# Per-tile order in the last output pieces of the first block and in the last down-projection of a two-block transformer kernel

### What is the reference?

```python
# first block, its end
y = concat(ya, yb) @ w_out                    # 2048 x 2048
h = x + rmsnorm(y, post_norm_g)
# second block, its start and its end
z = rms_norm(h, norm_mix) @ w_in_2            # 2048 x 8192
...
x = x + (silu(g @ w_gate) * (g @ w_up)) @ w_down   # g = rms_norm(x, norm_ffn); 5632 x 2048
return rms_norm(x, norm_final)
```

### What does the change do?

In the fourth output block of the first block, the last two pieces run as one unit, all 12 matmuls of tile 0 before the 12 of tile 1, and a semaphore tells when tile 0 is complete. Squares, sum, reciprocal root and the first 512 columns of the residual are done tile by tile. On VectorE `post_scale` of that block and the low part of piece 2 of the next block now come behind them. The first transposes are ordered by tile as well, and the hi and lo parts of the first group are signalled k step by k step.

In the last down-projection the weights of all eight pieces are kept (four of them in the memory of `hboth`), tile 0 runs through all four column chunks into the four score and auxiliary banks, and then tile 1 into the `acc` banks. Add, gain, squares, root, scaling and stores follow tile by tile; VectorE scales two chunks of a tile and SyncE stores them, ScalarE scales the other two and issues their stores itself.

```diff
-OUT_V = ((0, 0), (0, 1), (0, 2), (0, 3), (1, 0))
-OUT_S = ((1, 1), (1, 2), (1, 3))
+OUT_V = ((0, 1), (0, 1))
+OUT_S = ((2, 3), (2, 3))
...
+        late_hi = place("late_hi", [P, 4, 2, CW], F32R, at=o_h)
+        late_lo = place("late_lo", [P, 4, 2, CW], F32R, at=o_h + 16384)
...
 # TensorE, fourth output block of the first block
+                    if c == 3 and j == 6:
+                        pe.wait_ge(lo_ready, g + 2)
+                        pieces_by_tile(acc[n % 2], y_stat, (g % 4, (g + 1) % 4), 12)
+                        break
...
 # TensorE, last down-projection
-                piece(j % 4, j % 2 == 0, j % 2 == 1, acc[(U_TAIL + m) % 2], f_stat(1), 2 * (j % 2))
+            for i in range(TT):
+                if i:
+                    pe.wait_ge(down_added, 4 * last)
+                for j in range(8):
+                    if i == 0:
+                        pe.wait_ge(lo_ready, 8 * (Q_TAIL + 2) + j + 1)
+                    o = last_banks[i][j // 2]
+                    for k in range(2):
...
+                    if j % 2 == 1:
+                        done.then_inc(tile_done, 1)
...
 # ScalarE, high parts of the last block
+                if isinstance(q, int) and q == Q_TAIL + 2:
+                    act.wait_ge(piece_used, 8 * (Q_TAIL + 1) + (0 if j < 4 else j + 1))
+                    nc.scalar.activation(late_slot(whi, late_hi, j), raw[...], ACT.Copy).then_inc(hi_ready, 1)
+                    return
...
 # ScalarE, between the blocks and at the end
+                    if c == 0 and j == 2:
+                        y_squares(act, b - 1)
                     split(b, j)
                     attention_early(8 * b + j)
                     if c == 0 and j == 2:
-                        y_squares(act, b - 1)
                         stat_group(G_H1)
...
+                for n, c in enumerate(OUT_S[i]):
+                    o = outb[:, i, c * CW:(c + 1) * CW]
+                    nc.scalar.activation(o, o, ACT.Copy, scale=r4[:, i:i + 1]).then_inc(out_act, 1)
+                    act.wait_ge(out_act, 2 * i + n + 1)
+                    act.dma_start(out[0, i * P:(i + 1) * P, c * CW:(c + 1) * CW], o).then_inc(out_done, 16)
...
 # VectorE, between the blocks
+                    if c == 0 and j == 2:
+                        dve.wait_ge(post_scaled, 3)
+                        for i in range(TT):
+                            total(ssy[:, i, :], rp[:, i:i + 1], yvar, ysq, 7 + i)
+                            dve.wait_ge(yrstd, i + 1)
+                            h1_chunk(0, CW // 2, (i,))
+                            h1_chunk(CW // 2, CW, (i,))
+                        post_scale(b - 1)
+                        dve.wait_ge(post_scaled, 4)
                     split(b, j)
                     attention_early(8 * b + j)
                     if c == 0 and j == 2:
-                        post_scale(b - 1)
-                        dve.wait_ge(post_scaled, 4)
-                        dve.wait_ge(yrstd, 1)
-                        h1_chunk(0, CW // 2)
-                        h1_chunk(CW // 2, CW)
                         stat_group(G_H1)
...
 # VectorE, at the end (the adds, gains and scalings of before are gone)
+            for i in range(TT):
+                for m in range(4):
+                    last_add(i, m)
+                finish_tile(i)
...
 # GpSimd
-            rsqrt(rp).then_inc(yrstd, 1)
+            for i in range(TT):
+                pool.wait_ge(yvar, i + 1)
+                rsqrt(rp[:, i:i + 1]).then_inc(yrstd, 1)
...
-            rsqrt(r4).then_inc(last_rstd, 1)
+            for i in range(TT):
+                pool.wait_ge(last_var, i + 1)
+                rsqrt(r4[:, i:i + 1]).then_inc(last_rstd, 1)
```

More of the change, by code:

```diff
@@ L130 @@
 LATE.update({Q_WO2 + 1 + c: G_H2 + 2 * c for c in range(4)})
-OUT_V = ((0, 0), (0, 1), (0, 2), (0, 3), (1, 0))
-OUT_S = ((1, 1), (1, 2), (1, 3))
-OUT_ORDER = (("V", 0), ("S", 0), ("V", 1), ("V", 2), ("S", 1), ("V", 3), ("V", 4), ("S", 2))
+OUT_V = ((0, 1), (0, 1))
+OUT_S = ((2, 3), (2, 3))
 def dims(ap, *free):
@@ L330, in build @@
         gate_b_sum, a_sum, b_sum = sem("gate_b_sum"), sem("a_sum"), sem("b_sum")
+        y_tile0, h1_first_hi, h1_first_lo = sem("y_tile0"), sem("h1_first_hi"), sem("h1_first_lo")
+        tile_done = sem("tile_done")
         h2_added, h2sq, h2var, h2rstd = sem("h2_added"), sem("h2sq"), sem("h2var"), sem("h2rstd")
@@ L334, in build @@
         ff_gate_sum, ff_up_sum = sem("ff_gate_sum"), sem("ff_up_sum")
-        down_added, half_added = sem("down_added"), sem("half_added")
+        down_added = sem("down_added")
         last_sq, last_var, last_rstd, out_ready = sem("last_sq"), sem("last_var"), sem("last_rstd"), sem("out_ready")
-        out_gained, out_last = sem("out_gained"), sem("out_last")
+        out_gained, out_act = sem("out_gained"), sem("out_act")
         dve_steps, pool_steps, act_steps = sem("dve_steps"), sem("pool_steps"), sem("act_steps")
@@ L410, in stat_home, with late_slot, y_squares @@
             return hhi[:, k:k + 2, :], hlo[:, k:k + 2, :], 32 + k
-        def y_squares(act, b):
-            act.wait_ge(piece_used, 8 * b + 8)
+        last_banks = [[aux[0], aux[1], sbank[0], sbank[1]], [acc[0][0], acc[0][1], acc[1][0], acc[1][1]]]
+        def late_slot(w, late, j):
+            return late[:, j] if j < 4 else w[:, j - 4]
+        def y_squares(act, b, tiles=range(TT)):
             c = b - Q_WOUT
-            for i in range(TT):
+            for i in tiles:
+                if c == 3 and i == 0:
+                    act.wait_ge(y_tile0, 1)
+                else:
+                    act.wait_ge(piece_used, 8 * b + 8)
                 if c or i:
@@ L479, in aux_used, with pieces_by_tile @@
                 uses[0] += 1
+            def pieces_by_tile(banks, stat, slots, kt0):
+                for i in range(TT):
+                    for n, slot in enumerate(slots):
+                        for k in range(2):
+                            hi, lo = whi[:, slot, k, :], wlo[:, slot, k, :]
+                            sh, sl = stat(kt0 + 2 * n + k, i)
+                            nc.tensor.matmul(banks[i][:], sh, hi, start=False, stop=False)
+                            nc.tensor.matmul(banks[i][:], sh, lo, start=False, stop=False)
+                            done = nc.tensor.matmul(banks[i][:], sl, hi, start=False, stop=n == len(slots) - 1 and k == 1)
+                        if i == 1:
+                            done.then_inc(piece_used, 1)
+                    if i == 0:
+                        done.then_inc(y_tile0, 1)
             def piece(slot, first, last, banks, stat, kt0):
@@ L762, in h1_chunk @@
                 k = s - G_H1
[L763 to L767, removed]
+                pe.wait_ge(h1_ready, 2 * (k // 2 + 2))
+            banks = []
+            for i in range(TT):
+                for k in range(2):
+                    if i == 0:
+                        bank = aux_bank()
+                        banks.append(((bank, 0), (sbank[0], 0)) if k == 0 else ((bank, 0), (bank, TOK)))
+                        aux_used(("stat", G_H1 + k), (stat_ready, G_H1 + k + 1))
+                    pe.wait_ge(h1_ready, 2 * i + k + 1)
+                    for m in range(2):
+                        kt = 2 * k + m
+                        bank, at = banks[k][m]
+                        done = nc.tensor.transpose(bank[:, at + i * P:at + (i + 1) * P], xres[:, i, kt * P:(kt + 1) * P], ident)
+                    if i == 1:
+                        done.then_inc(aux_ready, 1)
             for c in range(12):
@@ L779, in _ @@
                     late(pe, b, j, transpose_group, aux_bank, aux_used)
-                    if c == 0:
+                    if c == 0 and j:
                         pe.wait_ge(stat_ready, G_H1 + j + 1)
@@ L788, in _ @@
                     elif c == 0:
-                        piece_turned(j, acc[n % 2], hhi, hlo)
+                        piece_turned(j, acc[n % 2], hhi, hlo, first=((h1_first_lo, 1), (stat_ready, G_H1 + 1)) if j == 0 else None)
                     else:
@@ L885, in _ @@
                 piece(j % 4, j % 2 == 0, j % 2 == 1, acc[(U_TAIL + m) % 2], f_stat(0), 2 * (j % 2))
[L886 to L892, removed]
-                piece(j % 4, j % 2 == 0, j % 2 == 1, acc[(U_TAIL + m) % 2], f_stat(1), 2 * (j % 2))
+            pe.wait_ge(stat_ready, G_FF + last + 1)
+            for i in range(TT):
+                if i:
+                    pe.wait_ge(down_added, 4 * last)
+                for j in range(8):
+                    if i == 0:
+                        pe.wait_ge(lo_ready, 8 * (Q_TAIL + 2) + j + 1)
+                    o = last_banks[i][j // 2]
+                    for k in range(2):
+                        hi, lo = late_slot(whi, late_hi, j)[:, k, :], late_slot(wlo, late_lo, j)[:, k, :]
+                        sh, sl = f_stat(1)(2 * (j % 2) + k, i)
+                        nc.tensor.matmul(o[:], sh, hi, start=j % 2 == 0 and k == 0, stop=False)
```

(83 more changed lines are left out.)

### What did one profiled run look like?

One profiled execution on the slowest core, in us unless ns is written; L12 is line 12 of the kernel. 1 busy time (PEld: TensorE's weight loads), 2 busy tenths in 40 slices (PEclk: granted clock), 3 DMA queues, 4 the chain that ended last, 5 costly groups with the idle time before them and its releaser, 6 DMA issues.

```text
span 1821.3 us, 24694 instructions
## 1 busy us (share of the span) xinstructions
PE 1788.1 (98%) x9943; PEld 1540.6 (85%) x9943; DVE 1105.9 (61%) x1316; ACT 813.5 (45%) x1135; POOL 157.3 (9%) x164
## 2 busy tenths in 40 slices
PE   7999999999999999999999999999999999999997
PEld 7999768888798788888888898888888888888886
DVE  4545755455566466567776556665665666666666
ACT  5334555544453544444444444344444444434443
POOL 0104465000000023000000000000000000000000
PEclk9999999999999999999999999999999999999998
DMA  9554433365486544565565556555555555555552
GB/s 323 186 174 139 139 116 130 125 207 187 139 256 190 156 139 139 162 185 182 188 185 186 186 184 208 190 194 189 189 184 184 186 194 186 193 186 184 185 186 91
DMA packets 253949, 324.67 MB, mean 178 GB/s; under 512 B 6048, under 2 KB 189984, under 8 KB 253344
## 3 DMA queue, kind: packets, MB, share of 16 engines
q1 hardware_dynamic: 251616, 320.31, 54.2%
q10 hardware_dynamic: 2256, 3.28, 0.5%
HBM read 321.47 MB, written 2.10 MB: 178 GB/s over the span
## 4 chain that ended last, share of the span: by engine, by line
issue 63%; PE 28%; POOL 5%; DMA 1%; ACT 1%; DVE 1%; SPq 0%; POOLq 0%; DVEq 0%
PE acc L528 4%; PE acc L488 4%; PE acc L490 4%; PE acc L489 4%; PE acc L529 2%; PE acc L516 2%; PE acc L517 2%; PE acc L515 2%; DMA raw<-w_in 1%; POOL ybuf L1983 1%; PE aux L650 1%; PE scores L616 1%; POOL tmp L1961 1%; POOL alibi L1974 1%; PE acc L502 0%
## 5 line engine op out<-in xcount | busy, mean ns | idle before, releaser
L1390 DVE TENSOR_TENSOR wlo<-raw,whi 128x1024 fp32r<-128x1024 f32 x591 | 736.0, 1246 | 590.0 <-ACT whi L1021 588.8
L1021 ACT ACTIVATE whi<-raw 128x1024 fp32r<-128x1024 f32 x591 | 625.5, 1060 | 763.8 <-PE acc L529 451.8
L528 PE MATMUL acc<-hboth,whi 128*128 128x512 f32 x2176 | 770.0, 399 | 0.0
L529 PE MATMUL acc<-hboth,wlo 128*128 128x256 f32 x2176 | 609.2, 280 | 0.0
L528 PEld LDWEIGHTS acc<-hboth,whi 128*128 128x128 f32 x2176 | 408.7, 188 | 101.9 <-issue 3.3
L529 PEld LDWEIGHTS acc<-hboth,wlo 128*128 128x128 f32 x2176 | 410.5, 189 | 0.4
L488 PE MATMUL acc<-whi,fhi 128*128 128x512 f32 x352 | 137.2, 390 | 0.0
L490 PE MATMUL acc<-whi,flo 128*128 128x512 f32 x352 | 137.1, 389 | 0.0
L489 PE MATMUL acc<-wlo,fhi 128*128 128x512 f32 x352 | 137.0, 389 | 0.0
L515 PE MATMUL acc<-xboth,whi 128*128 128x272 f32 x320 | 93.4, 292 | 6.3 <-DVE wlo L1390 6.3
L516 PE MATMUL acc<-xboth,whi 128*128 128x272 f32 x320 | 93.3, 292 | 0.0
(11 more groups left out here) (258 smaller groups left out, 2352.4 us busy)
## 6 DMA issues: line engine op xcount, KB each, us to landing
raw<-w_in SPq DMA_DIRECT2D x115, 1024.0 KB, 5.5
raw<-w_gate_up SPq DMA_DIRECT2D x88, 1024.0 KB, 5.0
raw<-w_down SPq DMA_DIRECT2D x44, 1024.0 KB, 5.1
raw<-w_out SPq DMA_DIRECT2D x32, 1024.0 KB, 5.1
raw<-w_branch_a SPq DMA_DIRECT2D x8, 1024.0 KB, 5.7
raw<-w_branch_b SPq DMA_DIRECT2D x8, 1024.0 KB, 5.7
xres<-x SPq DMA_DIRECT2D x1, 2048.0 KB, 16.4
bias<-rel_rows ACTq DMA_DIRECT2D x2, 1024.0 KB, 8.3
```

The source lines that it names most:

```text
L528: nc.tensor.matmul(o.rearrange("p (s t) -> p s t", t=TOK), hi, both[:, :, kt, 0:TOK], start=kt == 0, stop=False)
L529: done = nc.tensor.matmul(o[:, 0:TOK], lo, both[:, 0, kt, 0:TOK], start=False, stop=kt == tiles - 1)
L1021: nc.scalar.activation(whi[:, j % 4], raw[:, j // 2, 2 * (j % 2):2 * (j % 2) + 2, :], ACT.Copy).then_inc(hi_ready, 1)
L1390: nc.vector.tensor_tensor(wlo[:, j % 4], raw[:, j // 2, 2 * (j % 2):2 * (j % 2) + 2, :], whi[:, j % 4].bitcast(F32), ALU.subtract).then_in ...
```

### What were the times without the change?

| what | value |
|---|---|
| median of 3 executions | 1819.62 us (1819.14 to 1824.45) |
| the profiled execution, its own time | 1823.38 us |
| its span in the profile | 1821.3 us |
| PE busy | 1788.1 us, 98% |
| DVE busy | 1105.9 us, 61% |
| ACT busy | 813.5 us, 45% |
| longest PE wait inside the span | 6.3 us, at the first piece |
| PE wait for the residual between the blocks (L587 <- L1669) | 3.7 us |
| L1390, the low part of one piece, DVE | 1246 ns mean, 591 times |
| L1021, the high part of one piece, ACT | 1060 ns mean, 591 times |

### What did the forecast say?

TensorE, busy 98% of the span, was taken to bound the kernel; 3.5 us from the tail and 0.2 us from the gap made 3.7 us off 1819.6, so 1815.9 us, range 1813.2 to 1818.6.

### What happened to the run time?

About level: a run takes 0.21% less time than it did.

| what | before | after |
|---|---|---|
| median, 16 executions each | 1819.99 us | 1816.28 us |
| lowest and highest | 1819.14 to 1824.45 us | 1813.70 to 1818.94 us |
| ratio, 95% interval | | 0.9979 (0.9971 to 0.9987) |
| the profiled execution, its own time | 1823.38 us | 1813.70 us |
| its span | 1821.3 us | 1811.6 us |

The medians are 3.7 us apart, 0.2%. The two spans are 9.7 us apart, because the profiled execution of before was a long one and that of after the shortest. So the spans themselves aren't compared here, only distances between events inside them.

What follows compares the result with a forecast made beforehand.

Steps and rivals of the forecast that it cites:

- the places where TensorE stands still: The stretch behind TensorE's last matmul and the gap between the blocks; only these were said to be able to pay.
- The tail: Behind the last matmul: fewer squares before the scaling and stores ending sooner were to give 3.5 us.
- one square less: One of two squares after the last adds goes, a step of about 0.75 us; in the gap 0.72 us.
- less crowding: At the end, a store may land nearer 2.1 than 2.9 us after its issue, counted as 0.3 us.
- The last store's issue: At the end, four stores on two queues: last issue ends near 1815.3 instead of 1818.5, 3.2 us earlier.
- The gap: Between the blocks: the first matmul was to come near 486.4 instead of 486.60, 0.2 us sooner.
- the signal after the first low part: In the gap, signalling the first lo part of h alone was to save another 0.4 us.
- these two items: In the gap, two `post_scale` products of 0.69 us and one low part of 1.25 precede h's first lo part.
- The slow stretch behind the gap: Behind the gap between the blocks, TensorE's slow stretch was expected to stay.
- The weights: Last block: weights should be in time, VectorE needing 1.25 us a piece against 1.36 us of tile 0's matmuls.
- The rival, a gap so broken up that TensorE keeps its full clock: Between the blocks: TensorE keeping its full clock would save two us more; no chance of its own given.
- The other rival: Last block: late low parts stall tile 0 about 5 us; with a longer gap chain, 1821.4 us; slower: 0.04.

### Why the forecast of 3.7 us was right, and which of its steps were mis-sized

**The main cause.** The kernel got 3.7 us faster (1819.99 to 1816.28 us, 0.2%) because work of token tile 0 no longer stands behind the last matmul, above all its four stores, half of the result. From the start of the last matmul to the end of the span it was 12.03 us and is 8.29 us, 3.74 us less; with tile 0's stores held back to the end and all else of the change kept it was 11.09 us, so their early leaving is 2.80 of the 3.74 us. With the last down-projection alone changed the kernel took 1816.70 us against 1819.87 us; with the gap between the blocks alone changed it took 1819.96 us.

**That both numbers read 3.7 us is in part luck.** The forecast was 3.5 us behind the last matmul and 0.2 us between the blocks. The traces show 3.74 and 0.70 us, 4.4 us together, while the time shows 3.7 us with an interval of 2.4 to 5.3 us, and 1.9 us when the same kernel was measured again.

**TensorE's work itself was left alone.** The forecast said that only the places where TensorE stands still can pay. The count of matmuls is 9943 in both traces, and TensorE has no new wait in the last down-projection.

**The tail was forecast at 3.5 us and gave 3.74, but put together from other sizes.**
- The start of the scaling was to come 0.75 us sooner, for one square less. It came 1.28 us sooner. Missed was GpSimd's root: on one column of one tile it takes 0.56 us, where it took 1.07 us on two.
- The stores were to give the rest, 2.45 us for an issuing that ends sooner, with four stores on two queues, and 0.3 us for less crowding. Their early leaving gave 2.80 us. So the size of 2.75 us was right, but by another path: the forecast priced the time of issuing, and the runs show that the volume binds. With all eight stores at the end on two queues the issuing ended 4.10 us after the start of the scaling, on one queue in the kernel before 5.01 us, and yet the end came after 8.10 against 7.76 us. Both moved 2.10 MB at some 380 GB/s, 5.5 us; half of that is 2.8 us. The landings follow it: their median was 2.9 us before, 3.9 us with all eight stores at the end on two queues, and is 2.6 us in the changed kernel.
- The last store's issue was to end 3.2 us sooner against the last matmul, and ended 4.06 us sooner (5.22 instead of 9.28 us behind the last matmul's start); ScalarE needs 0.34 us for an issue, where SyncE's took 0.5 us in the median before. The end was to follow it 0.3 us sooner, for stores that land faster. It follows 0.3 us later (3.07 instead of 2.75 us). So part of the first miss is given back by the second.
- The second queue is worth nothing by itself, by the 8.10 against 7.76 us. The Trainium skill says in "DMA: Bandwidth & Descriptors", section "Issuing engines are not separate DMA queues", that transfers started by different engines interleave on the same 16 DMA engines and that a second issuer saves only the time to initiate; these traces agree: the issuing ended 0.91 us sooner and the last landing did not.

**The gap was forecast at 0.2 us and gave 0.70 us up to the first matmul.** This is the step that was mis-sized: "my sum puts the first matmul near 486.4 instead of 486.60". It came 6.03 us behind the last matmul of the output projection, which is 485.9 on the scale of the profile of before. One square less (0.72 us) was counted rightly, and the signal after the first low part gave 0.31 of its 0.4 us. Missed were the shorter root (0.55 instead of 0.73 us) and that neighbouring VectorE instructions start closer than their durations (the two products take 1.31 us and the weight's low part 1.15 us on the chain, not 1.38 and 1.25). The terms that the forecast names add up to 0.7 us later and not 0.2 us sooner; its sum comes out only with the 0.97 us for which VectorE had stood waiting for the transposes and ScalarE's high parts before its first low part, a wait that the new work fills and that the forecast does not name. That these two items now stand on the chain, and hold the gain small, was right: with both put behind the low parts of h the gap fell from 6.03 to 4.31 us.

**The slow stretch behind the gap did not simply stay.** The clock was at its lower level for 6.7 us around the gap before, for 3.4 us in two executions of the whole change, for 6.7 us in three other kernels whose gap had the same or a smaller size, and for some 10 us in one in which the code of the gap was as before. The two kernels with equal gaps of 6.03 us reached the second piece after 10.8 or 11.4 us. So of the 1.24 us between the profiles of before and after, 0.70 us is the change's, and 0.54 us varies from execution to execution as far as these runs show. The Trainium skill's page "TensorE: Matmul & The Clock Gate" says, in the section "Part 1: The HAM clock gate", of a kernel's start that the same kernel shows different numbers of matmuls at the low clock from run to run. In the middle of this kernel the same code varied too, 3.4 or 6.7 us behind an equal gap of 6.03 us, though the two executions of one program were alike. The rival, a gap so broken up that TensorE keeps its full clock, did not occur.

**The weights came in time.** VectorE finished the last low part of the last block at 1788.84, and the trace has no wait of TensorE for it. The other rival, a stall of 5 us there, did not occur.

**What stays open.** The distances add up to 4.4 to 5.0 us, the times of the whole change give 3.7 us in the first measurement and 1.9 us in the second, each with an interval of about 1.5 us to either side or a little more. Executions of both kernels differ by 3 us, with a matmul-only stretch of 1317.3 or 1314.3 us in the same program; whether the changed kernel meets the longer one more often, and so loses part of its gain, wasn't settled.

### What carries over to other kernels?

Where the end of a kernel stores its result, count what volume is left behind the last matmul before counting instructions: here the stores that left earlier paid 2.80 us and the shorter chain the other 0.94 us, and a second queue paid nothing. A chain cut by tile brings only what the engine that runs it leaves free: look at what used to run in the shadow of its waits, for it now stands in line. And when a program's own executions differ by 3 us, measure distances between events next to the change instead of spans.

### What did the runs show of the hardware that was not expected?

- The same stretch of back-to-back matmuls at full granted clock took two durations. Seven blocks of the branch stage, 128 matmuls each, took 22.61 us each in two executions and 22.19 us each in five, 3.0 us in all, and 851 or 868 matmuls fell into the same 150 us. One program showed both.
- GpSimd's root was shorter on one column in both places: 0.56 us on 128 x 1 and 1.07 us on 128 x 2 at the end of the kernel, 0.55 and 0.73 us between the blocks. Why the same 128 x 2 took 1.07 us in the one place and 0.73 us in the other is open.
- Eight stores of 128 x 512 fp32 at the end moved at some 380 GB/s from one queue or from two, and the last landed 7.76 or 8.10 us after the start of the scaling.
- Shortening a gap is worth less than its length when the matmuls behind it run at half clock: 1.72 us less gap brought the second piece 1.2 us nearer, at equal time at the lower level.
